# One block of weights in memory as two arrays of 4 KB rows instead of one array of 8 KB rows

**Trace summary.** The page is one execution under the profiler, slowest core; times in us unless marked ns, Lnnn a source line. Parts: engine busy times, 40 slices in busy tenths (PEclk is TensorE's granted clock), DMA queues, the critical chain, the costliest instruction groups (busy, mean ns, idle before and its releaser), DMA issues.

```text
span 791.0 us, 8005 instructions; the slowest of 8 cores (787.0 to 791.0 us)
## 1 busy us (share of the span) xinstructions
PE 618.6 (78%) x2853; PEld 267.1 (34%) x2853; DVE 128.5 (16%) x217; ACT 106.5 (13%) x180; POOL 10.8 (1%) x18
## 2 busy tenths in 40 slices
PE   3999999999999999985667766666666666656763
PEld 3845655555345643321222211211111112112232
DVE  4843265331210011100000000000000000000111
ACT  4722211202321120200011000000000000000111
POOL 1220000000000000000000000000000000000000
PEclk9999999999999999999999999999999999999998
DMA  8999999999999999999999999999999999999994
GB/s 259 320 342 337 330 307 324 290 335 338 343 344 337 336 340 342 344 324 345 345 341 337 340 341 338 342 343 340 337 340 341 341 337 343 339 340 324 300 341 139
DMA packets 37476, 259.48 MB, mean 328 GB/s; under 512 B 4288, under 2 KB 4672, under 8 KB 6976
## 3 DMA queue, kind: packets, MB, share of 16 engines
q1 hardware_dynamic: 37152, 258.20, 96.7%
q10 hardware_dynamic: 288, 0.79, 0.3%
HBM read 258.44 MB, written 0.52 MB: 327 GB/s over the span
## 4 chain that ended last, share of the span: by engine, by line
PE 42%; DMA 34%; SPq 21%; issue 1%; ACT 1%; DVE 1%; DVEq 0%; ACTq 0%
SPq L498 20%; PE ps L552 20%; DMA raw<-stream 13%; DMA late<-stream 6%; PE ps L621 4%; DMA w_slots<-stream 4%; PE ps L623 4%; PE ps L622 4%; DMA ckv<-stream 3%; PE ps L808 2%; PE ps L782 2%; DMA own_slot<-stream 2%; DMA x<-stream 2%; DMA ckv_t<-stream 2%; DMA sq_slot<-stream 2%
## 5 line engine op out<-in xcount | busy, mean ns | idle before, releaser
L552 PE MATMUL ps<-raw,h_f 128*64 128x512 f32 x256 | 64.2, 616 | 31.8 <-DMA raw<-stream 31.8
L552 PE MATMUL ps<-raw,x_g 128*64 128x512 f32 x280 | 64.6, 599 | 0.0
L621 PE MATMUL ps<-xs,w_split 128*128 128x512 f32 x128 | 53.0, 414 | 12.1 <-DVE xs L1269 12.1
L623 PE MATMUL ps<-xs,w_split 128*128 128x512 f32 x128 | 51.6, 403 | 0.0
L622 PE MATMUL ps<-xs,w_split 128*128 128x512 f32 x128 | 51.5, 403 | 0.0
L552 PE MATMUL ps<-raw,h_act 128*64 128x512 f32 x128 | 31.2, 602 | 18.9 <-DMA raw<-stream 18.9
L552 PEld LDWEIGHTS ps<-raw,h_f 128*64 128x64 f32 x256 | 17.8, 139 | 73.0 <-issue 73.0
L1481 DVE SCALAR_TENSOR_TENSOR g_work<-ps,rstd_wo,g_work 128x256 f32<-128x256 f32 x11 | 5.3, 484 | 205.7 <-ACT g_work L1154 205.7
L1154 ACT ACTIVATE g_work<-ps,rstd_wo 128x256 f32<-128x256 f32 x11 | 5.2, 473 | 214.1 <-PE ps L552 214.1
L621 PEld LDWEIGHTS ps<-xs,w_split 128*128 128x128 f32 x128 | 24.7, 193 | 26.5 <-issue 21.0
L552 PE MATMUL ps<-w_slots,h_f 128*64 128x512 f32 x96 | 23.7, 604 | 10.4 <-DMA w_slots<-stream 10.4
(11 more groups left out here) (311 smaller groups left out, 664.0 us busy)
## 6 DMA issues: line engine op xcount, KB each, us to landing
raw<-stream SPq DMA_DIRECT2D x107, 1024.0 KB, 13.9
w_slots<-stream SPq DMA_DIRECT2D x30, 1024.0 KB, 28.8
late<-stream SPq DMA_DIRECT2D x18, 1024.0 KB, 29.3
own_slot<-stream SPq DMA_DIRECT2D x15, 1024.0 KB, 16.8
sq_slot<-stream SPq DMA_DIRECT2D x9, 1024.0 KB, 31.8
tab<-stream SPq DMA_DIRECT2D x9, 1024.0 KB, 28.8
work<-stream SPq DMA_DIRECT2D x9, 1024.0 KB, 31.3
x<-stream SPq DMA_DIRECT2D x8, 1024.0 KB, 31.3
```

Of the source, the lines that this page charges most:

```text
L552: last = mm(acc(c)[rows, :], stationary[:, kt, :], weights[:, k * N:(k + 1) * N], start=j == 0, stop=j == units_of(c) - 1)
L621: mm(bank, hi[:, cols], xs[:, kt, 0, :], start=kt == 0, stop=False)
L623: last = mm(bank, lo[:, cols], xs[:, kt, 0, :], start=False, stop=kt == KD - 1)
```

**Starting point.**

| | before |
|---|---|
| time, median of 3 | 790.83 us (790.82 to 792.99) |
| the profiled execution, span | 791.0 us |
| spans of the 8 cores | 787.0 to 791.0 us |
| granted TensorE clock, mean of a core | 0.988 to 0.993 |
| PE busy | 618.6 us (78%) |
| DVE, ACT, POOL busy | 128.5, 106.5, 10.8 us |
| moved by DMA | 259.48 MB in 37476 packets, mean 328 GB/s |

**Reference program.**

```python
u = rmsnorm(h, g_mix[i])
z = u @ w_in[i]                       # q, k, v, latents, rotary key, two gates
...                                   # attention A and B, each with its own projection
merged = jax.nn.sigmoid(ga) * ya + jax.nn.sigmoid(gb) * yb
h = h + merged @ w_o[i]
gu = rmsnorm(h, g_ffn[i]) @ w_gate_up[i]            # (2048, 11264)
g_, u_ = gu[..., :D_FF], gu[..., D_FF:]
h = h + (jax.nn.silu(g_) * u_) @ w_down[i]          # (5632, 2048)
e = rmsnorm(p[i] @ w_ple_proj[i], g_ple_post[i])
gate = jax.nn.sigmoid(rmsnorm(h, g_ple[i]) @ w_ple_gate[i])
h = h + gate * e
```

**Change tried.** In memory a block is now two arrays, one for each half of the columns. Each has 128 rows of 4 KB, and its rows are 4096 + 256 = 4352 bytes apart, where the 8 KB rows were 8192 + 512 = 8704 apart. The bytes that a block takes in memory and the bytes that are moved stay as they were. A whole block is still one transfer, of three dimensions: for each partition a row of the first array, then one of the second, side by side in the slot. A half is a transfer from one of the arrays.

```diff
-GAP = 128
+GAP = 64
...
-                sp.dma_start(raw_at(b)[:, cols], stream[SOURCE[b]][:, cols]).then_inc(loaded, 16)
+                sp.dma_start(raw_at(b)[:, cols], stream[SOURCE[b]][h][:, 0:UNIT]).then_inc(loaded, 16)
...
-                    sp.dma_start(raw_at(b), stream[SOURCE[b]][:, 0:BLOCK]).then_inc(raw_in[s], 16)
+                    halves = stream[SOURCE[b]].rearrange("h p c -> p h c")[:, :, 0:UNIT]
+                    sp.dma_start(raw_at(b).rearrange("p (h c) -> p h c", h=2), halves).then_inc(raw_in[s], 16)
...
-    spaced = np.zeros((len(STREAM), P, BLOCK + GAP), np.float32)
-    spaced[:, :, 0:BLOCK] = np.stack([blocks[b] for b in STREAM])
+    spaced = np.zeros((len(STREAM), 2, P, UNIT + GAP), np.float32)
+    spaced[:, :, :, 0:UNIT] = np.stack([blocks[b].reshape(P, 2, UNIT).transpose(1, 0, 2) for b in STREAM])
```

**Effect.** Change in run time: +1.9%.

The change makes the kernel 1.9% slower: ratio 1.0186, 95% interval 1.0170 to 1.0203. It took 805.62 and 807.11 us, where the kernel before took 790.57 to 792.99 us. In three more executions (826.63 to 843.22 us) cores of one die or both ran at a lower clock, 0.85 to 0.96, which happens to the kernel before too, and such executions are left out of every time and ratio in this document.

The account below looks back on a forecast made before the run. The prediction took the kernel to be bound by its stream of weights, so only the stream's rate or a gap in it moves the end. Sum: 790.8 + 0 (packets and pitch) + 0 (queue), about 791 us, range 781 to 805.

Parts of the forecast that it names:

- What bounds the kernel: Whole kernel: bound by its stream of weights, DMA share 1.00 at 340 GB/s from 300 to 700 us.
- The price of a 4 KB packet: Whole stream: extra 4 KB packets cost about 0 us, read from 343 GB/s at 8 to 20 us.
- The count of packets: Whole stream: some 31,500 more packets, of 4 KB instead of 8 KB, for the same bytes.
- The order of the addresses and the pitch: Whole stream: a partition's two packets some 557 KB apart, and the new pitch, cost about 0 us.
- strongest way to slower: Some 770 us of stream: rate falls 2%, 340 to 333 GB/s, adding 16 us, 807 us; slower by over 0.3% 0.32.
- The queue: Middle of the kernel: queue is full, issues go at the pace of landing; holding fewer bytes costs 0 us.
- the half that was allowed for: Queue: with twice the descriptors it may hold half the bytes, which still keeps all engines fed, 0 us.

**Why the prediction was wrong.**

The prediction was 791 us, no change, with a range of 781 to 805 us; the kernel took 805.62 and 807.11 us, and the ratio to the kernel before is 1.0186 (1.0170 to 1.0203).

**The main cause.** Each 8 KB row comes as two packets of 4 KB, and the stream of weights, which sets the kernel's pace, runs slower with them: 332 instead of 340 GB/s from 200 to 700 us, on every core within 1 GB/s, for the same 259.48 MB. With the old layout and addresses and nothing changed but a cut of each row into two packets, the kernel took 802.83 to 804.09 us (ratio 1.0148) at 333 GB/s; with a cut into four packets 832.97 and 833.69 us (1.0525) at 318 GB/s. The cut into two packets alone makes four fifths of the loss. Each further packet takes 8 to 9 ns of an engine's time: 385.5 ns for 8 KB as one packet, 393.6 as two, 412.2 as four.

**What bounds the kernel: right.** The prediction said that only the rate of the stream or a gap in it moves the end. The stretches show it: DMA share 1.00 before and after, and 8 in 332 GB/s over the 500 us from 200 to 700 are 12.0 us, where the profiled spans differ by 13.1 us.

**The price of a 4 KB packet: wrong, and this is the step that failed.** The prediction put it at about 0 us, since the transfers of 4 KB at the start of the kernel before, from 8 to 20 us, run at 343 GB/s, as fast as the long stretch at 340. The packets there were indeed of 4 KB, but that was one core of eight, over 12 us, while the kernel starts. The parts of that stretch on the same core 1, and the whole of it on two others (columns as in the other stretches; kernel before):

```profile
core 1: us, PE busy (x) PEld busy (x) DVE busy (x) ACT busy (x) POOL busy (x), PEclk, DMA share, GB/s
...
8.00:12.00 4.00, 0.00 (x0) 0.00 (x0) 1.98 (x3) 3.19 (x5) 0.89 (x2) 1.00 0.97 293
12.00:16.00 4.00, 3.86 (x9) 3.11 (x10) 3.31 (x5) 3.15 (x6) 0.89 (x3) 1.00 1.02 398
16.00:20.00 4.00, 4.00 (x15) 3.17 (x15) 3.40 (x5) 2.50 (x3) 0.00 (x0) 1.00 1.02 339
```

```profile
core 0: us, PE busy (x) PEld busy (x) DVE busy (x) ACT busy (x) POOL busy (x), PEclk, DMA share, GB/s
...
8.00:20.00 12.00, 6.54 (x18) 5.24 (x19) 8.55 (x11) 9.58 (x12) 1.75 (x4) 1.00 1.00 327
...
core 7: us, PE busy (x) PEld busy (x) DVE busy (x) ACT busy (x) POOL busy (x), PEclk, DMA share, GB/s
...
8.00:20.00 12.00, 8.08 (x26) 6.22 (x27) 7.96 (x10) 7.63 (x11) 1.64 (x3) 1.00 1.00 269
```

The 343 GB/s is a mean of 293, 398 and 339, so the rate had not settled. From 8 to 20 us the eight cores read 327, 343, 326, 349, 340, 318, 344 and 269 GB/s, mean 327, while from 300 to 700 us they agree within 1 GB/s. A loss of 8 GB/s can't be seen in a stretch that differs by 80 from core to core and by 105 within one; the reading couldn't carry a term of 0 us in a sum where 1% is 8 us. The term that was set at 0 is worth 0.0148 x 790.8 = 11.7 us by the cut at the old addresses, of 0.0186 x 790.8 = 14.7 us in all. The count of packets was a little off and changes nothing here: some 31,500 more were forecast, 30,464 came.

**The order of the addresses and the pitch: right that they cost little.** The prediction put them at about 0 us. With the two rows of a partition side by side in one array, not 557 KB apart, the kernel took 805.23 to 807.92 us; with one transfer for each array 803.3 to 806.7 us; both run at 331 to 334 GB/s. The prediction's strongest way to slower named a loss of 2% of the rate, which is the size that was measured, but by the distance of the arrays or engines that meet on them: the right size by a cause that one array side by side rules out. The term is perhaps not quite 0: the one array with rows 4352 bytes apart took on average 3.1 us (0.4%) more than the old layout with its rows cut into two packets, 802.83 to 804.09 us, and no overlap between the two. Whether the pitch or the gap between the two rows does that is not shown.

**The queue: the reading was right in kind, the term of 0 us right.** Fewer bytes are in flight, 22.4 instead of 33.1 us to landing from 300 to 700 us, which is two thirds and not the half that was allowed for. From 600 to 700 us, where four blocks are in flight in both kernels (12.1 and 12.7 us), the rates are 340 and 332 all the same.

**Where the price of a packet arises: open.** The 8 to 9 ns are measured here between 8 KB, 4 KB and 2 KB packets. The Trainium skill, "DMA: Bandwidth & Descriptors", section "Why small descriptors are slow (HBM only)", names a fixed overhead of about 3 cycles for each packet on the bus inside the DMA engine. The runs here agree in that each packet has a price that is nearly fixed; none of them splits its 8 to 9 ns into parts, so how much of it is that overhead is not shown. The Trainium skill, "HBM Reference", section "Specifications (TRN2)", puts the share of a core at about 358 GB/s when both cores of a pair stream. The 340 GB/s here, with all eight cores streaming, are 5% under it, and the rate still moved with the packet, to 333 and 318: a limit of memory shared by two cores did not hide the cost of the packet. Whether that cost arises in the engine itself or in how memory serves a smaller request was not told apart by a run.

**What to carry to other kernels.**

In a kernel that a stream of loads paces, with the DMA share at 1.00, count the packets as well as the bytes: here 30,464 more packets of the same bytes took 12 to 15 us of 791. Keep the contiguous run of a partition as long as the slot allows, 8 KB rather than 4 KB (longer runs were not measured), and lay halves side by side in memory when a transfer takes both. And before a small effect is set to zero by a short stretch of one core, look at the same stretch on all cores and at its parts: their spread is the error of the reading.

**What the runs showed of the hardware that was not expected.**

- Between 8 KB and 2 KB a further packet costs a nearly fixed 8 to 9 ns of an engine's time (385.5, 393.6 and 412.2 ns for 8 KB in one, two and four packets), with eight cores streaming at once.
- What was in flight was limited neither by bytes nor by a plain count of packets: from 300 to 700 us a block lands after 33.1 us with 8 KB packets, 22.2 us with 4 KB and 17.0 us with 2 KB (the kernels with cut rows), at 340, 333 and 318 GB/s. That is 10.7, 7.1 and 5.2 blocks of 1 MB in flight, or about 1,370, 1,800 and 2,640 packets (us times GB/s, over the bytes of a block; the time from issue to landing holds the 3 us or so that the issue of a whole block takes). With two transfers of half a block in place of a whole one, 17.0 us at 331 GB/s are again 10.7 transfers and some 1,370 packets, now of 4 KB. What sets the limit is not shown.
- Twice the number of transfers, each of half the size, left the rate at 331 or 332 GB/s.
